# Moving the final norm's sum of squares from the projection stage into the stage before it, onto GpSimd

## The edit

In `Ple`, GpSimd adds up the squares of tiles 0 to 6 as ScalarE makes them (tile 7 is added by the second of two matmuls), so ScalarE's square waits for GpSimd's addition as well as for VectorE's. VectorE's step on `acc2`, with its wait for the square, comes ahead of the context's steps (`dve_lo`, `dve_y`), and `late` is gone, so the weight split of an odd job comes ahead of the stage's work. In `SecondIn` the matmul of `acc2` with ones stands ahead of all of job 1 (before: ahead of its third step), the two matmuls of the plain sum stand ahead of job 2, ScalarE makes the factor at job 6, and `x` is scaled in jobs 7 to 14. The squares and sums in jobs 6 to 15 are gone. The wait of the decay tables' load is on other semaphores.

```diff
--- before.py
+++ after.py
@@ -1812,7 +1812,8 @@
     def load(self, sp, in2):
 
         sp.wait_ge(in2.summed, 1)
-        sp.wait_ge(in2.hi, KT)
+        sp.wait_ge(in2.made, 1)
+        sp.wait_ge(in2.scaled, 1)
         for dst, key in ((self.ctx_steps, "ctx_steps"), (self.rel, "rel"), (self.steps, "steps")):
             sp.dma_start(dst[:, :, :], self.pr.dram[key].rearrange("p (a t) -> p a t", a=2)).then_inc(self.landed, 16)
         sp.dma_start(self.table[:, :, :], self.pr.dram["rope_ret"].rearrange("p (a t) -> p a t", a=2)).then_inc(self.rope_in, 16)
@@ -2601,8 +2602,8 @@
         self.pr, self.x, self.of, self.modulation, self.context = pr, x, of, modulation, context
         self.p_raw, self.p_hi, self.p_lo, self.sig, self.acc2 = p_raw, p_hi, p_lo, sig, acc2
         self.jobs = [Job(pr.taken + n, moving if n % 2 == 0 else split_parts(p_hi, p_lo, 2)) for n in range(2 * KT)]
-        (self.p_in, self.p_hi_made, self.p_lo_made, self.gate, self.sigmoid, self.mul, self.added, self.sq, self.acc2_made
-         ) = (pr.sem("ple_" + k) for k in ("in", "hi", "lo", "gate", "sig", "mul", "add", "sq", "acc2"))
+        (self.p_in, self.p_hi_made, self.p_lo_made, self.gate, self.sigmoid, self.mul, self.added, self.sq, self.acc1_made,
+         self.acc2_made) = (pr.sem("ple_" + k) for k in ("in", "hi", "lo", "gate", "sig", "mul", "add", "sq", "acc1", "acc2"))
 
     def load(self, pool):
         pool.dma_start(self.p_raw[:, :, :], self.pr.dram["p"].rearrange("(k p) t -> p k t", p=P)).then_inc(self.p_in, 16)
@@ -2646,6 +2647,7 @@
                 act.wait_ge(pr.sum_added, (KT - 2) * pr.sum_uses)
                 act.wait_ge(pr.sum_done, pr.sum_uses)
             elif tile >= 2:
+                act.wait_ge(self.acc1_made, max(1, tile - 2))
                 act.wait_ge(self.acc2_made, tile - 1)
             nc.scalar.activation(pr.sum_sq[:, tile % 2, :], self.x[:, tile, :], ACT.Square).then_inc(self.sq, 1)
 
@@ -2670,12 +2672,6 @@
             nc.vector.tensor_tensor(sig[:, tile % 2, :], bank, sig[:, tile % 2, :], ALU.mult).then_inc(self.mul, 1)
             dve.wait_ge(self.mul, tile + 1)
             nc.vector.tensor_tensor(x[:, tile, :], x[:, tile, :], sig[:, tile % 2, :], ALU.add).then_inc(self.added, 1)
-            if 1 <= tile <= 4:
-                for k in range(2 * tile - 2, 2 * tile):
-                    self.context.dve_lo(dve, k)
-            if tile < 4:
-                for k in range(2 * tile, 2 * tile + 2):
-                    self.context.dve_y(dve, k)
             dve.wait_ge(self.sq, tile + 1)
             if tile == 0:
                 nc.vector.tensor_scalar(self.acc2[:, :], pr.sum_sq[:, 0, :], pr.gains[:, 4, 0:1], None, ALU.mult).then_inc(self.acc2_made, 1)
@@ -2683,9 +2679,21 @@
                 dve.wait_ge(self.acc2_made, tile)
                 nc.vector.scalar_tensor_tensor(self.acc2[:, :], pr.sum_sq[:, tile % 2, :], pr.gains[:, 4, tile:tile + 1], self.acc2[:, :],
                                                ALU.mult, ALU.add).then_inc(self.acc2_made, 1)
-
-    def late(self, n):
-        return n % 2 == 1
+            if 1 <= tile <= 4:
+                for k in range(2 * tile - 2, 2 * tile):
+                    self.context.dve_lo(dve, k)
+            if tile < 4:
+                for k in range(2 * tile, 2 * tile + 2):
+                    self.context.dve_y(dve, k)
+
+    def pool(self, pool):
+        pr, nc = self.pr, self.pr.nc
+        for k in range(1, KT - 1):
+            pool.wait_ge(self.sq, k + 1)
+            if k > 1:
+                pool.wait_ge(self.acc1_made, k - 1)
+            one = pr.sum_sq[:, 0, :] if k == 1 else pr.sum_acc[:, :]
+            nc.gpsimd.tensor_tensor(pr.sum_acc[:, :], one, pr.sum_sq[:, k % 2, :], ALU.add).then_inc(self.acc1_made, 1)
 
 
 class SecondIn(Stage):
@@ -2693,9 +2701,6 @@
 
 
     FIRST = 3
-    SQUARES = 2 * FIRST
-    SUM = SQUARES + KT + 1
-    SCALED = SUM + 1
 
     def __init__(self, pr, x, ple, context, y, a_hi, a_lo, factor, dests, ctx_dests, tiles, scales, decays):
         self.decays = decays
@@ -2709,9 +2714,8 @@
         self.order, self.dests, self.ctx_dests, self.scales = order, dests, ctx_dests, scales
         base = pr.taken
         self.jobs = [Job(base + tiles.index(n), con if c else lat, TC if c else T) for n, c in order]
-        (self.out, self.summed, self.log, self.made, self.y_made, self.hi, self.lo, self.sq, self.sq_sum, self.rms, self.rms_log, self.rms_made,
-         self.scaled) = (pr.sem("in2_" + k) for k in ("out", "sum", "log", "made", "y", "hi", "lo", "sq", "sq_sum", "rms", "rms_log",
-                                                      "rms_made", "scaled"))
+        (self.out, self.summed, self.log, self.made, self.y_made, self.hi, self.lo, self.rms, self.rms_log, self.rms_made, self.scaled) = (
+            pr.sem("in2_" + k) for k in ("out", "sum", "log", "made", "y", "hi", "lo", "rms", "rms_log", "rms_made", "scaled"))
 
     def batches(self):
         f = self.FIRST
@@ -2721,14 +2725,16 @@
         pr, nc = self.pr, self.pr.nc
         if n == 0:
             pe.wait_ge(self.context.lo_made, KT)
-        if n == self.SUM:
-            pe.wait_ge(self.sq_sum, KT - 1)
-            nc.tensor.matmul(pr.bank[6], pr.c["ones"], pr.sum_acc[:, :], start=True, stop=True).then_inc(self.rms, 1)
+        if n == 1:
+            pe.wait_ge(self.ple.acc2_made, KT)
+            nc.tensor.matmul(pr.bank[7], pr.c["ones"], self.ple.acc2[:, :], start=True, stop=True).then_inc(self.summed, 1)
+        if n == 2:
+            pe.wait_ge(self.ple.acc1_made, KT - 2)
+            nc.tensor.matmul(pr.bank[6], pr.c["ones"], pr.sum_acc[:, :], start=True, stop=False)
+            pe.wait_ge(self.ple.sq, KT)
+            nc.tensor.matmul(pr.bank[6], pr.c["ones"], pr.sum_sq[:, 1, :], start=False, stop=True).then_inc(self.rms, 1)
 
     def ready(self, pe, n, k):
-        if n == 1 and k == 2:
-            pe.wait_ge(self.ple.acc2_made, KT)
-            self.pr.nc.tensor.matmul(self.pr.bank[7], self.pr.c["ones"], self.ple.acc2[:, :], start=True, stop=True).then_inc(self.summed, 1)
         if n == self.FIRST:
             pe.wait_ge(self.lo, k + 1)
 
@@ -2746,12 +2752,7 @@
         for k in {1: range(0, 2), 2: range(2, 4), 3: range(4, KT)}.get(n, ()):
             act.wait_ge(self.y_made, k + 1)
             nc.scalar.activation(self.a_hi[:, k, :], self.y[:, k % 4, :], ACT.Identity, bias=pr.mod[:, 0, k:k + 1]).then_inc(self.hi, 1)
-        k = n - self.SQUARES
-        if 0 <= k < KT:
-            if k >= 2:
-                act.wait_ge(self.sq_sum, k - 1)
-            nc.scalar.activation(pr.sum_sq[:, k % 2, :], self.x[:, k, :], ACT.Square).then_inc(self.sq, 1)
-        if n == self.SUM:
+        if n == 2 * self.FIRST:
             act.wait_ge(self.rms, 1)
             nc.scalar.activation(self.factor[:, 1, :], pr.bank[6], ACT.Ln, scale=1.0 / D, bias=pr.eps(0)).then_inc(self.rms_log, 1)
             act.wait_ge(self.rms_log, 1)
@@ -2776,14 +2777,7 @@
                     dve.wait_ge(self.hi, k)
                     nc.vector.scalar_tensor_tensor(self.a_lo[:, k - 1, :], self.y[:, (k - 1) % 4, :], pr.mod[:, 0, k - 1:k],
                                                    self.a_hi[:, k - 1, :].bitcast(F32), ALU.add, ALU.subtract).then_inc(self.lo, 1)
-        k = n - self.SQUARES
-        if 1 <= k < KT:
-            dve.wait_ge(self.sq, k + 1)
-            if k > 1:
-                dve.wait_ge(self.sq_sum, k - 1)
-            nc.vector.tensor_tensor(pr.sum_acc[:, :], pr.sum_sq[:, 0, :] if k == 1 else pr.sum_acc[:, :], pr.sum_sq[:, k % 2, :], ALU.add)\
-                .then_inc(self.sq_sum, 1)
-        k = n - self.SCALED
+        k = n - 2 * self.FIRST - 1
         if 0 <= k < KT:
             dve.wait_ge(self.rms_made, 1)
             nc.vector.scalar_tensor_tensor(self.x[:, k, :], self.x[:, k, :], pr.param("norm_final")(k), self.factor[:, 1, :],
```

## The computation

```python
# end of the first block
    h = rmsnorm(x, norm_ple[i])
    x = x + jax.nn.sigmoid(h @ w_ple_gate[i]) * (p[i] @ w_ple_proj[i])
return rmsnorm(x, norm_final)

# start of the second block; x is what the first block returned
h = _modulate(_rmsnorm(x, norm1_g), sh1, sc1)
hc = _modulate(_rmsnorm(xc, norm1_g), csh1, csc1)
... = jnp.split(h @ w_in, SPLIT_IDX, axis=-1)
... = hc @ w_in (some columns)
x = x + g1 * (... @ w_out)             # the residual needs x after norm_final
```

## Where the time went without the edit

| | us |
|---|---|
| median of 3 runs (1791.83 to 1792.57) | 1792.54 |
| time of the profiled execution | 1791.83 |
| its span | 1789.8 |
| TensorE busy in the span | 1716.2 (96%) |
| VectorE / ScalarE / GpSimd busy | 1048.5 / 710.6 / 105.3 |
| TensorE's waits from 984 to 1215 us for `w_lo` of line 408: sum of 3 | 4.5 |
| these three, in order of time (at 1001.8, 1049.4, 1076.0) | 0.97, 2.01, 1.52 |

### Its profile

How to read it: one execution, slowest core, us unless ns; L and a number is a source line. 1 busy time by engine, 2 the same in 40 slices (tenths; PEclk the granted TensorE clock), 3 DMA queues, 4 the chain that set the end, 5 groups by cost and what they waited for, 6 DMA issues and landing times. The chain is left out here.

```text
span 1789.8 us, 29746 instructions
## 1 busy us (share of the span) xinstructions
PE 1716.2 (96%) x12672; PEld 1349.6 (75%) x12672; DVE 1048.5 (59%) x1468; ACT 710.6 (40%) x1059; POOL 105.3 (6%) x126
## 2 busy tenths in 40 slices
PE   7999999999999999999999999998898899999997
PEld 5666768888876888888888788874466678888885
DVE  6757586667537657667665752327784544343433
ACT  4344544424226343232324544335664334232322
POOL 2000000000000110001111000003100100000001
PEclk9999999999999999999999999999999999999998
DMA  5112221010035344436563222230001223222321
GB/s 210 59 59 77 94 85 38 30 46 30 23 141 179 120 152 153 164 137 228 186 215 112 77 82 83 83 110 0 1 1 60 71 83 105 95 96 93 106 95 47
DMA packets 49075, 171.15 MB, mean 96 GB/s; under 512 B 5536, under 2 KB 6944, under 8 KB 48176
## 3 DMA queue, kind: packets, MB, share of 16 engines
q1 hardware_dynamic: 39184, 133.00, 21.5%
q0 software_dynamic: 9760, 36.25, 6.0%
HBM read 160.84 MB, written 8.39 MB: 95 GB/s over the span
## 5 line engine op out<-in xcount | busy, mean ns | idle before, releaser
L367 PE MATMUL pair<-h_hi,w_hi 128*128 128x512 f32 x1032 | 416.5, 404 | 26.0 <-DVE h_lo L765 12.4
L369 PE MATMUL pair<-h_hi,w_lo 128*128 128x512 f32 x1032 | 404.9, 392 | 0.0
L368 PE MATMUL pair<-h_lo,w_hi 128*128 128x512 f32 x1032 | 404.9, 392 | 0.0
L408 DVE TENSOR_TENSOR w_lo<-w_raw,w_hi 128x1024 fp32r<-128x1024 f32 (+2 forms) x225 | 265.4, 1184 | 182.0 <-ACT w_hi L390 181.7
L390 ACT CAST w_hi<-w_raw 128x1024 fp32r<-128x1024 f32 (+2 forms) x225 | 222.1, 990 | 224.2 <-PE pair L369 219.9
L367 PEld LDWEIGHTS pair<-h_hi,w_hi 128*128 128x128 f32 x1032 | 195.8, 190 | 83.4 <-issue 22.4
L368 PEld LDWEIGHTS pair<-h_lo,w_hi 128*128 128x128 f32 x1032 | 195.7, 190 | 42.8 <-issue 4.1
L369 PEld LDWEIGHTS pair<-h_hi,w_lo 128*128 128x128 f32 x1032 | 195.4, 189 | 41.8
L367 PE MATMUL pair<-ff_f_hi,w_hi 128*128 128x512 f32 x512 | 199.7, 390 | 0.6 <-issue 0.6
L369 PE MATMUL pair<-ff_f_hi,w_lo 128*128 128x512 f32 x512 | 199.2, 389 | 0.0
L368 PE MATMUL pair<-ff_f_lo,w_hi 128*128 128x512 f32 x512 | 199.2, 389 | 0.0
(11 more groups left out here) (417 smaller groups left out, 2517.1 us busy)
## 6 DMA issues: line engine op xcount, KB each, us to landing
w_raw<-in_w_ff SPq DMA_DIRECT2D x128, 512.0 KB, 3.3
mod_w<-in_w_mod POOLq DMA_DIRECT2D x48, 512.0 KB, 3.6
w_raw<-in_w_in SPq DMA_DIRECT2D x22, 512.0 KB, 3.3
w_raw<-in_w_gate SPq DMA_DIRECT2D x16, 512.0 KB, 3.4
w_raw<-in_w_out SPq DMA_DIRECT2D x16, 512.0 KB, 3.3
w_raw<-in_w_rwkv SPq DMA_DIRECT2D x15, 512.0 KB, 3.2
w_raw<-in_w_da SPq DMA_DIRECT2D x12, 512.0 KB, 4.5
w_raw<-in_w_ple_gate SPq DMA_DIRECT2D x8, 512.0 KB, 3.2
```

Source lines behind the costliest of these rows:

```text
L367: nc.tensor.matmul(out, w_hi, x_hi, start=(k == 0), stop=False)
L368: nc.tensor.matmul(out, w_hi, x_lo, start=False, stop=False)
L369: last = nc.tensor.matmul(out, w_lo, x_hi, start=False, stop=(k == kt - 1))
L408: nc.vector.tensor_tensor(lo[:, s % SPLIT_SLOTS, 0:cols], pr.raw[:, w % RAW_SLOTS, 0:cols], hi[:, s % SPLIT_SLOTS, 0:cols].bitcast(F32), A ...
```

## Expected

TensorE was taken to set the pace from Ple to the end of SecondIn. The terms 2.5 + 1.6 + 1.9 - 1.0 gave +5.0 us, 1797.5 us, expected between 1794.2 and 1801.5, with chance 0.72 of slower.

## Measured

Run time went up by 0.61%.

| | us |
|---|---|
| before, median of 4 runs (1791.83 to 1793.36) | 1792.55 |
| changed, median of 4 runs (1803.21 to 1805.17) | 1804.25 |
| ratio, with its 95% interval | 1.0061 (1.0049 to 1.0073) |
| profiled execution of the changed kernel: time, span | 1804.77, 1802.6 |

The change made the kernel 11.7 us slower by the medians of 4 runs each, and 10.9 by the ratio, which takes in 26 runs of the changed kernel (median 1803.4); both are well beyond the forecast of 5.0. TensorE's timeline says where: the table holds the times between four of its matmuls, which the traces of both kernels have, one profiled execution of each.

The account below looks back on a forecast made before the run.

Parts of the forecast that it names:

- one ones-matmul: SecondIn, jobs 6 to 23: work removed beside a never-waiting TensorE is worth nothing, except job 15's ones-matmul, about 1.0 us.
- the new order alone: Ple: exposed square wait, 0.70 us, and small split's cast wait, about 0.2 net, make VectorE slower, 7.4 us against 6.85.
- the sum's term of +2.5 us for the stage of gate and projection: Ple: some 0.6 us lost on each of three tiles and 0.7 on the first, sum +2.5 us.
- the start of the second block's input stage: Start of SecondIn: TensorE's wait grows from 2.01 us to 3.6, +1.6; two new ones-matmuls ahead of job 2, +1.9.
- The warning that the first wait of the stage might bring the clock down: A first wait of 1.8 us may lower the granted clock, as the 2.01 us wait did, for another 2 us.
- The other side: Ple: idle VectorE absorbs the square, 0.97 us returns; only sums remain, +1.6, 1794.1 us; chances 0.06 faster, 0.22 same.

## Looking back

### Why the prediction was wrong

**The main cause.** In the stage of gate and projection, VectorE's new order (the step that adds a tile's square to `acc2`, here the acc2 step, ahead of the context's steps, and a projection's weight split ahead of the tile's own product) made VectorE slower than TensorE on each of the three tiles with two pairs of context steps. GpSimd's additions, which hold up VectorE's steps, made that worse. The kernel went from 1792.55 to 1804.25 us. With VectorE's order of before put back, and GpSimd's additions kept, it took 1792.16 us, beside 1791.89 for the kernel before. With the new order kept, and GpSimd adding only 8 of 512 columns, it took 1797.3 us. With both it took 1790.52. So the order accounts for 6.8 us where the additions are cut short (1797.3 less 1790.52), and the whole additions for 1.6 us in the old order (1792.16 less 1790.52) but for 6 to 7 in the new one: 1804.25 less 1797.3 is 7.0, and the distances of these two from the kernel before timed beside each, 11.7 and 5.4, differ by 6.3. What had room to hide before the reordering had none after it. No run undoes only one of the two moves of the order; by the timeline the wait for the square makes 0.70 of the 1.05 us that a tile grew by, and the small split's wait for its cast 0.22.

**Right: TensorE sets the pace of the input stage's later jobs, and the work taken out of them is worth nothing but one ones-matmul.** From the first latent matmul to the attention block TensorE took 143.86 us before and 142.90 after; the forecast was 1.0 us less. GpSimd, at 1.29 us for each of six additions, was never waited for by TensorE.

**Right in kind and nearly in size: the new order alone slows VectorE's chain.** The prediction said that the exposed wait for the square (0.70 us) and the small weight split's wait for its cast lift a tile with two pairs of context steps from 6.51 us to 7.4, past TensorE's 6.85, and that the stage loses 2.5 us. With GpSimd's additions cut to 8 columns such a tile took 7.56 us, and the stage 61.87 us against 58.96, 2.9 more. The order of a chain matters here because the split of the next gate's weight stands at its end: whatever delays any step ahead of it delays TensorE's next job.

**Wrong: the acc2 step was taken at its old time, and GpSimd as free.** This is the step that failed, in the sum's term of +2.5 us for the stage of gate and projection, and the largest part of the miss: 5.1 of 6.7 us. The prediction gave GpSimd's additions no cost and no reason for that. The step is released by the same square as GpSimd's addition. It took 1.89 us on the six tiles where the two began together and 0.75 on the last, so a tile with two pairs of context steps took 8.66 us and not 7.4, and the stage lost 7.56 us and not 2.5. The difference of 1.14 us is most of GpSimd's 1.29. When the addition was made to start behind that step, the step fell to 0.76 us, but the one behind it, on other tiles, went from 0.87 to 1.91 us, and the kernel took 1804.56 us. The cost is in running beside each other, not in sharing a tile.

The trace of before already had the sign of it, in the stage ahead. GpSimd's timeline there, then VectorE's: the weight split that starts during an addition takes 1.53 us, the one that starts after an addition has ended takes 1.22.

```profile
960.03 1.34 POOL L778 TENSOR_TENSOR norm_pair<-norm_pair,norm_sq 128x512 f32<-128x512 f32 x1 [4.06 <-ACT norm_sq L760]
```

```profile
960.91 1.53 DVE L408 TENSOR_TENSOR w_lo<-w_raw,w_hi 128x1024 fp32r<-128x1024 f32 x1 [0.70 <-ACT w_hi L390]
...
973.15 1.22 DVE L408 TENSOR_TENSOR w_lo<-w_raw,w_hi 128x1024 fp32r<-128x1024 f32 x1 [1.66 <-ACT w_hi L390]
```

**Mis-sized: the start of the second block's input stage.** The prediction put it at +3.5 us: a wait of 3.6 us in place of 2.01, and two new ones-matmuls. With the additions cut short the wait was 3.59 us, as said, but the stretch grew by only 1.5 us (13.54 to 15.03). The sum had added all this to a stretch whose matmuls behind the wait had run at a lower clock, and in this trace they ran at the full one. The windows tell how the clock went; the columns are the stretch, busy time and count of TensorE, its weight loads, VectorE, ScalarE and GpSimd, then the granted clock (1.00 is 2.4 GHz, 0.50 is 1.2), DMA share and GB/s. First the kernel before, then the one with the additions cut short, then the changed kernel:

```profile
1049.00:1053.00 4.00, 3.63 (x12) 2.60 (x13) 1.45 (x2) 0.48 (x1) 0.00 (x0) 0.59 0.54 180
```

```profile
1056.00:1060.00 4.00, 4.00 (x27) 3.49 (x28) 1.44 (x2) 2.90 (x5) 0.00 (x0) 1.00 0.38 133
```

```profile
1060.00:1064.00 4.00, 3.88 (x12) 2.85 (x13) 1.29 (x2) 1.97 (x3) 0.00 (x0) 0.50 0.41 137
```

A wait of 2.01 us was followed by a clock of 0.59, one of 3.59 us by 1.00, and the changed kernel's of 4.51 us by 0.50. Against the trace with short additions the changed kernel's lost on two counts: a wait 0.9 us longer, since VectorE came late to the last tile (its gate product began 0.17 us ahead of the first context matmul, and 1.19 with short additions), and 6.57 us from the first ones-matmul to the second where the other took 3.83. So the term came out at +5.23: +2.6 up to the first ones-matmul in place of +1.6, and +2.65 behind it in place of +1.9. The longer wait follows from the hold-up of VectorE. The clock does not follow from the length of the wait by these three, and each is one profiled execution, the one with short additions the fastest of its five runs (1795.92 us, the others up to 1799.42); whether its clock stays up in every run is not shown. The warning that the first wait of the stage might bring the clock down did not come true there: after a wait of 1.67 us the granted clock stayed at 1.00. It came down at the next stage's start instead.

**The other side did not come.** The strongest way to end not slower was that VectorE's idle gaps would absorb the exposed wait for the square. Even with the additions cut short they did not, and the kernel took 1.0034 (1.0021 to 1.0047) times as long as the one before.

### What to carry to other kernels

Before moving a step in an engine's order, measure that engine's period against the pacing engine's for one round of the loop: here 6.51 against 6.85 us, so 0.34 us was all that could be added to a tile, and the reordering alone added 1.05. Work handed to GpSimd is not free because GpSimd is idle: look at which VectorE step the same semaphore releases, count the GpSimd time as VectorE time where that step reads two operands from on-chip memory, and place it where VectorE has a gap. A wait for a producer belongs behind work that does not need it, as the context's steps stood between the square and its use.

### What the runs showed of the hardware

VectorE's elementwise steps with two inputs in on-chip memory and GpSimd's additions ran almost one at a time, in either direction. Beside an addition, steps of 0.75, 0.87 (a pair) and 1.21 us took 1.89, 1.91 and 2.32 us; and an addition that came while a context step ran took 1.59 us in place of 1.29. The start in the record does not say who goes first: in the changed kernel VectorE's step is recorded 0.04 us ahead of the addition, and it is VectorE's step that was held.

A VectorE step with only one operand in on-chip memory was not held up. The kernel before shows it in its attention block. There GpSimd multiplies two operands from on-chip memory (line 1902), VectorE multiplies a result in TensorE's bank by a table (line 2068) and then adds two operands from on-chip memory (line 2071). GpSimd's timeline, then VectorE's, first without GpSimd running, then beside it:

```profile
1213.62 6.56 POOL L1902 TENSOR_TENSOR ret_in<-ret_in,rt_table 128x512 f32<-128x512 f32 x4 [8.12 <-PE pair L1914]
```

```profile
1205.97 0.68 DVE L2068 TENSOR_TENSOR rt_turned<-pair,rt_table 128x512 f32<-128x512 f32 x1
1206.68 0.69 DVE L2071 TENSOR_TENSOR ret_in<-ret_in,rt_turned 128x512 f32<-128x512 f32 x1
...
1217.29 0.68 DVE L2068 TENSOR_TENSOR rt_turned<-pair,rt_table 128x512 f32<-128x512 f32 x1
1218.00 1.04 DVE L2071 TENSOR_TENSOR ret_in<-ret_in,rt_turned 128x512 f32<-128x512 f32 x1
```

The step with one such operand takes 0.68 us either way, the one with two 1.04 in place of 0.69.

The Trainium skill states on the page "SBUF — State Buffer", section "Who interferes with whom", that a VectorE instruction with two SBUF inputs (SBUF is the on-chip memory) contends with a GpSimd instruction that reads SBUF. In its section "Summary: rules for kernel authors" it states that the second of the two to issue blocks until the first is done. The traces agree on the hold-up, with the durations above: 1.89 us is GpSimd's 1.29 and 0.60 more; which of the two issued first they do not show. The section "Who interferes with whom" also states that a VectorE instruction with at most one SBUF input, outside certain fast modes, does not contend; the 0.68 us with and without GpSimd beside it agree.
